# Turning and splitting the raw residual at the first four norms, and applying the tokens' factors at the evictions of the next stage

### Which function is being tuned?

```python
def rmsnorm(x, g):
    xf = x.astype(jnp.float32)
    y = xf * lax.rsqrt(jnp.mean(xf * xf, axis=-1, keepdims=True) + EPS)
    return (y * g.astype(jnp.float32)).astype(x.dtype)

a = rmsnorm(h, attn_norm[i]);  proj = a @ w_in[i]          # norm 0: mixers of block 1
h = h + jnp.concatenate([oa, ob, oc], axis=-1) @ w_out[i]
c = rmsnorm(h, ffn_norm[i])                                # norm 1
h = h + conv_ffn(c, w_gate[i], w_up[i], conv_w[i], conv_b[i], w_down[i])
e = rmsnorm(h, ple_norm[i])                                # norm 2
h = h + jax.nn.sigmoid(e @ w_ple_gate[i]) * (p[i] @ w_ple_proj[i])
...                                                        # norm 3: mixer of block 2
...                                                        # norm 4: the 16384 experts of PEER
```

### What was edited?

At the first four norms the residual is turned as it is, with no factor (`flip`); `AH` and `AL` are made from it with the gain alone (`high`, `lows`). The sums of squares and the factors are found in a task beside the next stage (`stats`), and applied later: in row stages as the `scale` of ScalarE's eviction, in feature stages by a multiplication with `RSR`, the factors along the free axis on all partitions, which two small matmuls (`spread`) make. Half or more of the transposes of norms 1, 2 and 3 are placed inside the stage ahead (`early`), those of norm 0 in two halves around the start of V1; the residual is loaded in halves of columns, and evictions of row stages go column by column. In HG, F, QK1, XB, DT, QK2, Z and QK3 a tile is now built by three matmuls of 256 columns for each of its 16 steps (`plain_unit`) in place of one of 512 and one of 256 (`fm_unit`), so that no ScalarE copy of a half is needed. GU keeps its two halves and gets one more VectorE operation for each of 44 pairs of tiles. Norm 4 stays as it was.

```diff
@@ TensorE
-            def norm(m):
+            def flip(m, g):
+                c = g // 2
                 if m == 0:
-                    e.wait_ge(s_k, 5)
+                    e.wait_ge(s_x[g // 4], 32)
+                    if g >= 4:
+                        e.wait_ge(n_al, 2 * g - 6)
+                elif m == 1:
+                    e.wait_ge(s_add, 12 if g < 4 else 14 if g < 6 else 16)
+                elif m == 2:
+                    e.wait_ge(s_add, 20 if g < 4 else 22 if g < 6 else 24)
+                else:
+                    e.wait_ge(s_pv, 8 if g < 4 else 12 if g < 6 else 16)
+                for k in (2 * g, 2 * g + 1):
+                    for t in range(2):
+                        o = (k % 2) * 256 + t * 128
+                        last = tr(B[TURNED[m][g]][:, o:o + 128], h[:, t, k * 128:(k + 1) * 128])
+                last.then_inc(n_p, 1)
+
+            def spread(m, wait, bank):
+                for _ in range(wait):
+                    yield
+                e.wait_ge(n_v, NV[m] + 6)
+                e.wait_ge(n_al, 16 * m + 16)
+                for t in range(2):
+                    last = mm(B[bank][:, t * 128:(t + 1) * 128], small[:, 12 + t:13 + t].to_broadcast([128, 128]), ident[:, :])
+                last.then_inc(n_p, 1)
+                yield
...
+            def plain_unit(bank, free):
                 def unit(u, i, kh):
                     if kh == 0:
+                        e.wait_ge(*free(i))
+                    w = weights(u)
+                    for kk in range(8):
+                        k = kh * 8 + kk
+                        last = mm3(B[bank(i)][:, 0:256], [a[:, kk * 128:(kk + 1) * 128] for a in w],
+                                   (AH[:, k, :], AL[:, k, :]), k == 0, k == 15)
+                    last.then_inc(s_u, 1)
+                return unit
...
-            norm(0)
-            rows(U["V1"], range(16), 2, tasks, nothing, row_unit(0, 16, act_lhs, *after_norm(0)), nothing)
+            e.wait_ge(s_k, 5)
+            for g in range(4):
+                flip(0, g)
+            tasks.add(spread(0, 10, 7))
+            rows(U["V1"], range(16), 2, tasks, nothing,
+                 row_unit(0, 16, act_lhs, turned(0), lambda ch, j: (n_v, NV[0] + 7) if ch and j == 3 else None), nothing,
+                 lambda ch, n: flip(0, 4 + n) if ch == 0 and n < 4 else None)
...
+            def early(m, at):
+                return lambda ch, n: [flip(m, n - at), flip(m, n - at + 1)] if ch == 1 and n in (at, at + 2) else None
...
-            norm(1)
+            for g in range(4, 8):
+                flip(1, g)
+            tasks.add(spread(1, 2, 0))
...
             rows(U["WDN"], range(44), 2, tasks, nothing,
-                 row_unit(6, 44, ht_lhs, lambda ch, k: ch or e.wait_ge(f_v[k % 4], 6 * (k // 4) + 6), wdn_free), nothing)
+                 row_unit(6, 44, ht_lhs, lambda ch, k: ch or e.wait_ge(f_v[k % 4], 7 * (k // 4) + 7), wdn_free), nothing,
+                 early(2, 4))
...
-            norm(2)
-            rows(U["PL"], range(16), 2, tasks, nothing, row_unit(10, 16, act_lhs, *after_norm(2)), nothing)
-            norm(3)
-            rows(U["V2"], range(16), 1, tasks, nothing, row_unit(12, 16, act_lhs, *after_norm(3)), nothing)
+            rows(U["PL"], range(16), 2, tasks, nothing,
+                 row_unit(10, 16, act_lhs, turned(2), lambda ch, j: (s_pp, 8) if ch else (n_al, 48)), nothing, early(3, 4))
+            tasks.add(spread(3, 8, 7))
+            rows(U["V2"], range(16), 1, tasks, nothing,
+                 row_unit(12, 16, act_lhs, turned(3), lambda ch, j: (n_al, 50 + 2 * j)), nothing,
+                 lambda ch, n: [flip(3, 4 + 2 * n), flip(3, 5 + 2 * n)] if n < 2 else None)
@@ ScalarE
+            def high(m, g):
+                e.wait_ge(n_p, NP[m] + g + 1)
+                for k in (2 * g, 2 * g + 1):
+                    act(AH[:, k, :], B[TURNED[m][g]][:, (k % 2) * 256:(k % 2) * 256 + 256], ACT.Copy,
+                        scale=col(GAIN[m], k)).then_inc(n_ah, 1)
...
             def ev_v1(ch, t, c, u):
                 half_done(ch, t, c, u)
-                cp(V1[:, t, hcol(2 * ch + c)], B[4 * ch + 2 * t + c]).then_inc(s_v1, 1)
+                if (ch, t, c) == (0, 0, 0):
+                    e.wait_ge(n_v, NV[0] + 6)
+                act(V1[:, t, hcol(2 * ch + c)], B[4 * ch + 2 * c + t], ACT.Copy,
+                    scale=small[:, 12 + t:13 + t]).then_inc(s_v1, 1)
@@ VectorE
-            def summed(o, y, bank):
-                e.wait_ge(s_half, y + 1)
-                tt(o, o, bank[0:o.shape[0], 0:256], ALU.add).then_inc(s_sum, 1)
+            def scaled(o, u, bank):
+                e.wait_ge(s_u, u)
+                tt(o, bank[0:o.shape[0], 0:256], RSR[0:o.shape[0], :], ALU.mult).then_inc(s_sum, 1)
...
                 tt(p2, p2, BP2[3 - n][:, :, 0:256], ALU.add).then_inc(v, 1)
+                if i == 0:
+                    e.wait_ge(n_v, NV[1] + 7)
+                e.wait_ge(v, 7 * r + 1)
+                tt(p2, p2, bm(RSR, 2), ALU.mult).then_inc(v, 1)
```

More of the change, by code:

```diff
@@ L109, in fm_tiles, with rows @@
         tasks.tick()
-def rows(u0, ks, halves, tasks, need, unit, ev):
+def rows(u0, ks, halves, tasks, need, unit, ev, after=None):
     u = u0
@@ L119, in rows @@
             u += 1
+            if after is not None:
+                after(ch, n)
             tasks.tick()
-        for t in range(2):
-            for c in range(2):
+        for c in range(2):
+            for t in range(2):
                 ev(ch, t, c, u)
@@ L671, in rs_rows, with add_h @@
                 act(w, o, ACT.Square).then_inc(a, 1)
-            def add_h(H, t, c, u, i):
+            def add_h(i, t, c, junk):
                 e.wait_ge(s_add, i)
-                if (t, c) == (0, 2):
-                    expln()
-                square(B[BANKS[H][2 * t + c % 2]], h[:, t, hcol(c)], t, c).then_inc(n_sq, 1)
+                e.wait_ge(n_sq, i - 1)
+                square(junk, h[:, t, hcol(c)], t, c).then_inc(n_sq, 1)
             e.dma_start(cols[:, 0:NCOL], colsd).then_inc(s_c, 16)
[L681 to L685, removed]
+            e.wait_ge(s_c, 16)
+            for g in range(4):
+                high(0, g)
+                if g < LA:
+                    hi(g)
             def ev_v1(ch, t, c, u):
                 half_done(ch, t, c, u)
-                cp(V1[:, t, hcol(2 * ch + c)], B[4 * ch + 2 * t + c]).then_inc(s_v1, 1)
-            rows(U["V1"], range(16), 2, tasks, nothing, unit, ev_v1)
+                if (ch, t, c) == (0, 0, 0):
+                    e.wait_ge(n_v, NV[0] + 6)
+                act(V1[:, t, hcol(2 * ch + c)], B[4 * ch + 2 * c + t], ACT.Copy,
+                    scale=small[:, 12 + t:13 + t]).then_inc(s_v1, 1)
+            tasks.add(stats(0, 4, [(t, c) for c in range(4) for t in range(2)],
+                            lambda t, c: junk[:, t * 2048 + c * 512:t * 2048 + c * 512 + 512], True))
+            rows(U["V1"], range(16), 2, tasks, nothing, unit, ev_v1,
+                 lambda ch, n: high(0, 4 + n) if ch == 0 and n < 4 else None)
             e.wait_ge(s_lb, 1)
             act(small[:, 16:20], small[:, 16:20], ACT.Exp).then_inc(s_lba, 1)
-            def half(o, i, u, bank):
-                e.wait_ge(s_u, u)
-                cp(o, bank[0:o.shape[0], 256:512]).then_inc(s_half, 1)
             def gate(p):
@@ L829, in _ @@
             rows(U["WO1"] + 16, order1[8:16], 2, tasks, need1, unit,
-                 lambda ch, t, c, u: add_h(4 + ch, t, 2 * ch + c, u, 9 + 4 * ch + 2 * t + c))
+                 lambda ch, t, c, u: None if ch + c == 2 else add_h(9 + 4 * ch + 2 * c + t, t, 2 * ch + c, M[:, 0:512]))
             tasks.drain()
-            norm(1, False)
+            e.wait_ge(s_u, U["GU"])
+            for g in range(8):
+                high(1, g)
+            tasks.add(stats(1, 0, [(0, 3), (1, 3)], lambda t, c: B[1], False))
             ht = set()
@@ L872, in _ @@
-            cp(pth[:, :], PT).then_inc(s_pth, 1)
+                 lambda ch, t, c, u: add_h(17 + 4 * ch + 2 * c + t, t, 2 * ch + c, JK2), down)
             def ev_pp(ch, t, c, u):
                 half_done(8 + ch, t, c, u)
[L876 to L880, removed]
+                cp(PP[:, t, hcol(2 * ch + c)], B[BANKS[8 + ch][2 * c + t]]).then_inc(s_pp, 1)
@@ L882, in ev_ple, with embed @@
+            def embed(ch, n):
+                if ch == 1:
+                    high(2, 4 + 2 * n)
+                    high(2, 5 + 2 * n)
+            rows(U["PP"], range(2), 2, tasks, nothing, unit, ev_pp, embed)
+            tasks.add(stats(2, 0, [], None, True))
             def ev_ple(ch, t, c, u):
+                if (ch, t, c) == (1, 1, 1):
+                    e.wait_ge(s_u, u)
+                    for g in range(4):
+                        high(3, g)
                 half_done(10 + ch, t, c, u)
-                act(SG[:, t, hcol(2 * ch + c)], B[BANKS[10 + ch][2 * t + c]], ACT.Sigmoid).then_inc(s_sg, 1)
@@ L885, in ev_ple @@
[L885 to L894, removed]
```

(121 more changed lines are left out.)

228 lines of the change are left out of this document (121 added, 107 removed).

### Where does the old version spend its time?

One profiled execution on the slowest core, in us unless ns is written; L12 is line 12 of the kernel. 1 busy time (PEld: TensorE's weight loads), 2 busy tenths in 40 slices (PEclk: granted clock), 3 DMA queues, 4 the chain that ended last, 5 costly groups with the idle time before them and its releaser, 6 DMA issues.

```text
span 3134.0 us, 41700 instructions
## 1 busy us (share of the span) xinstructions
PE 3036.6 (97%) x16450; PEld 2642.3 (84%) x16450; DVE 2297.1 (73%) x3417; ACT 1703.2 (54%) x2558; POOL 465.7 (15%) x316
## 2 busy tenths in 40 slices
PE   7999999999999999989999899989999999999999
PEld 6888777888888887778787689989999998888887
DVE  4467666666666444557766579999998898999996
ACT  5455555444444344555456545569995555555554
POOL 1000000000000000000000000122223323666551
PEclk9999999999999999999999999999999999999999
DMA  5653444555555555545344556778889999999996
GB/s 185 191 164 128 130 158 156 188 186 186 187 187 189 192 193 183 162 155 187 122 136 147 175 176 218 253 261 289 293 289 346 354 363 355 404 392 385 380 391 240
DMA packets 198915, 726.65 MB, mean 232 GB/s; under 512 B 22209, under 2 KB 22337, under 8 KB 197953
## 3 DMA queue, kind: packets, MB, share of 16 engines
q1 hardware_dynamic: 160992, 585.44, 54.7%
q0 software_dynamic: 37360, 136.79, 12.0%
q10 hardware_dynamic: 368, 1.75, 0.2%
HBM read 719.24 MB, written 4.19 MB: 231 GB/s over the span
## 4 chain that ended last, share of the span: by engine, by line
PE 89%; DVE 5%; ACT 3%; DMA 2%; issue 1%; ACTq 0%; DVEq 0%
PE b L1974 88%; DVE wlo L1206 2%; DMA raw<-in_dn 2%; ACT ar L605 1%; DVE ar L1195 1%; ACT whi L609 1%; DVE ar L1203 1%; PE b L1982 1%; DVE aa L1203 0%; DVE hsb L1883 0%; ACT oh L605 0%; ACT aa L605 0%; ACT L612 0%; ACT b L606 0%; ACT ar L606 0%
## 5 line engine op out<-in xcount | busy, mean ns | idle before, releaser
L1206 DVE TENSOR_TENSOR wlo<-raw,whi 128x1024 fp32r<-128x1024 f32 x1030 | 1251.6, 1222 | 518.9 <-ACT whi L609 515.9
L1974 PE MATMUL b<-aa,whi 128*128 128x512 f32 (+1 forms) x4896 | 1600.3, 385 | 5.8 <-DVE wlo L1206 5.6
L609 ACT ACTIVATE whi<-raw 128x1024 fp32r<-128x1024 f32 x1030 | 1078.2, 1055 | 647.9 <-DMA raw<-in_up 169.1
L1974 PE MATMUL b<-aa,wlo 128*128 128x256 f32 (+1 forms) x4896 | 1266.3, 269 | 0.0
L1974 PEld LDWEIGHTS b<-aa,whi 128*128 128x128 f32 x4896 | 903.5, 188 | 129.0 <-issue 9.0
L1974 PEld LDWEIGHTS b<-aa,wlo 128*128 128x128 f32 x4896 | 927.8, 190 | 19.7 <-issue 4.1
L1974 PE MATMUL b<-whi,aa 128*128 128x512 f32 x1152 | 372.3, 401 | 21.3 <-DVE aa L1206 17.5
L1974 PE MATMUL b<-whi,asb 128*128 128x512 f32 x1092 | 366.0, 389 | 0.4 <-DVE ex L1195 0.4
L609 ACT ACTIVATE ar<-b 128x512 f32<-128x512 f32 (+4 forms) x193 | 92.4, 486 | 393.4 <-PE b L1974 381.9
L595 POOL DMA_INDIRECT aaf<-in_up,ex x128 | 265.8, 2077 | 167.2 <-DVE aaf L1203 163.8
L1974 PE MATMUL b<-wlo,asb 128*128 128x512 f32 x728 | 283.2, 389 | 0.0
(11 more groups left out here) (167 smaller groups left out, 2635.6 us busy)
## 6 DMA issues: line engine op xcount, KB each, us to landing
raw<-in_dn SPq DMA_DIRECT2D x256, 512.0 KB, 5.4
raw<-in_up SPq DMA_DIRECT2D x182, 512.0 KB, 6.9
raw<-in_wgu SPq DMA_DIRECT2D x176, 512.0 KB, 4.6
raw<-in_wdn SPq DMA_DIRECT2D x88, 512.0 KB, 4.7
raw<-in_w1fm SPq DMA_DIRECT2D x74, 512.0 KB, 4.2
raw<-in_w2fm SPq DMA_DIRECT2D x74, 512.0 KB, 3.8
raw<-in_wo SPq DMA_DIRECT2D x64, 512.0 KB, 3.7
hsb<-in_up SPq DMA_DIRECT2D x44, 512.0 KB, 7.3
```

The costliest lines, as they stand in the source:

```text
L609: return e.activation(o, i, ACT.Copy)
L1206: return e.tensor_tensor(o, a, high.bitcast(F32), ALU.subtract)
L1974: return e.matmul(o, l, r, start=start, stop=stop)
```

### What were the times without the change?

| | before |
|---|---|
| median of 3 runs | 3138.28 us (3136.28 to 3139.29) |
| the profiled execution | 3135.87 us |
| its span | 3134.0 us |
| TensorE busy | 3036.6 us (97%) |
| TensorE weight loads busy | 2642.3 us (84%) |
| VectorE busy | 2297.1 us (73%) |
| ScalarE busy | 1703.2 us (54%) |
| GpSimd busy | 465.7 us (15%) |
| mean DMA | 232 GB/s |
| granted TensorE clock, mean | 0.989 |

### What did the forecast say?

TensorE, busy 97% of the span, was taken to bound the kernel. Gains of 10, 8, 9 and 10 us at four norms plus 3 us of clock summed to 40 us: 3098 us, range 3084 to 3114.

### Faster or slower?

Change in run time: -1.2%.

| | before | after |
|---|---|---|
| median | 3137.28 us (4 runs, 3134.97 to 3139.29) | 3097.44 us (4 runs, 3095.86 to 3104.26) |
| ratio | | 0.9877, 95% interval 0.986 to 0.9895 |
| the profiled execution, its span | 3135.87 us, 3134.0 us | 3095.86 us, 3093.9 us |
| TensorE busy | 3036.6 us (97%) | 3034.1 us (98%) |
| ScalarE / VectorE busy | 1703.2 / 2297.1 us | 1669.2 / 2318.7 us |

The account below looks back on a forecast made before the run.

Parts of the forecast that it names:

- Idle time at the norms is what can be won: First four norms: TensorE idles 16.4, 6.8, 10.1 and 9.4 us, on the path since nothing else fills it.
- 50 to 55 us said to stand open: Idle time at the first four norms plus roughly 12 us of low-part waits; not all of it was expected won.
- the roughly 12 us of waits for low parts of the activations: Counted as open at the first four norms, out of 17.5 us of such waits in the whole kernel.
- The clock gives back 3 us: Granted clock only 0.83 to 0.94 around the first four norms; fewer gaps should return 3 us.
- Terms by norm: 10, 8, 9, 10 us: Gains expected at the first, second, third and fourth norm; with 3 us for the clock, 40 us.
- The third norm's term: Around the third norm, 10.1 us idle; transposes turned inside the stage ahead were to gain 9 us.
- a gap of 3 us: Second norm: first tile needs 16 low parts in 5.6 us, VectorE takes 0.41 us each; gap stays, gain 8 us.
- Half of the transposes inside the stage ahead: Third and fourth norms turned inside the stage ahead, 9 and 10 us; second's last four groups follow the last sum, 8 us.
- "64 transposes of a norm" and 1.1 us for a group of four: Transposes stay on TensorE, now between matmuls where they filled gaps; four groups, 1.1 us each, enter the first stage.
- Three matmuls of 256 columns are free: Tiles built from 512 plus 256 columns: 256-column starts 0.12 us apart, half of 0.24, so no cost expected.
- The rival by which a weight load of 0.19 us could not hide behind 256 columns: Triples take 0.57 instead of 0.35 us, 1184 times; kernel ends near 3355 us; chance of any slower result 0.04.

### Why was the prediction right?

Forecast were 3098 us within 3084 to 3114; measured were 3097.44 us, a ratio of 0.9877. **The main cause is that TensorE no longer waits at a norm for the tokens' factors before it turns the activations.** Two versions of the changed kernel, with this wait and the work it waits for put back at the first, second and fourth norm and without, and the transposes at the same places in both, took 3123.05 and 3097.45 us, 25.6 us apart (four runs each; an estimate from their intervals is 25.6 give or take 7). By their traces it is 9.7 us at the first norm, 7.5 us at the second and 8.3 us at the fourth. At the first norm the version with the wait also waits for the whole residual and loads a table behind that, so that its first transposes start 4.2 us later than in the kernel before; without that, the wait accounts for an estimated 21 us of the 39.8 us gained, still the largest part.

- **Idle time at the norms is what can be won.** Right. Before, transposes stood 14.9, 5.4 and 8.5 us behind ScalarE at three norms; after, those waits are gone. In the four stretches with these norms (the start to HG, WO1 to GU, WDN to PL, PL to XB) TensorE's idle time fell by some 32 us, from 48.9 to 17.2. Wrong was one item of the 50 to 55 us said to stand open: the roughly 12 us of waits for low parts of the activations are not at these norms. They stand in the output projections of the mixers, and 15.5 of their 17.5 us are still there. The forecast sum does not use them.
- **The clock gives back 3 us.** Right in kind, too small in size. With the wait put back 32 transposes of the second norm took 6.38 us at a granted clock of 0.57, without it 3.66 us at 1.00; in the kernel before and in the changed one the clock of the 30 us at the second norm was 0.89 and 1.00. These 2.7 us are inside the 25.6 us. The four stretches with the norms became 39.4 us shorter in the traces, of which some 32 us are idle time; the difference, an estimated 8 us, goes with work that ran faster: by the granted clock the time at 1.2 GHz in them fell from 36 to 9 us, part of it idle. TensorE ran at 1.2 GHz behind gaps of 4.6, 7.8 and 3.7 us and at 2.4 GHz where it came from running matmuls or from a gap of 2.0 us. The Trainium skill says the same in "TensorE: Matmul & The Clock Gate", section "What's actually happening": the array's default state is throttled, and activity releases it. By that rule, the trace agrees.
- **Terms by norm: 10, 8, 9, 10 us and 3 us for the clock, 40 in all.** The lead of the changed kernel over the kernel before grew by 9.6, 9.0, 12.5 and 8.4 us from one end to the other of the stretches with the four norms, 39.5 us with what the clock gave. The sum held, the terms less so: 37 us of idle time were forecast and some 32 won, 3 us of clock and some 8 won. That the time hit 3098 us to within 1 us is luck as well: the mixers' first stages cost 4.2 us that the sum had at nothing, and 4.4 us came back in the stretch of the fifth norm and behind it, where the change did not set out to win anything (1.8 and 2.6 us). The third norm's term was too small, because the 4.8 us wait for the embedding operand was booked as idle time of the norm, while it is a part of its own: with the early load of that operand alone the kernel before took 3130.5 us, 7 us less. The second norm was expected to keep a gap of 3 us and kept none; the fourth kept one of 3.7 us.
- **Half of the transposes inside the stage ahead.** The prediction gave the third and fourth norm more for it than the second. That step did not hold for the fourth: with the transposes of the second and fourth norm behind the stage ahead, and no wait, the kernel took 3097.45 us, the same. Sixteen transposes cost TensorE some 2 us at either place (1.91 us behind the stage, twice 1.04 us inside it), and behind the stage they fill a gap in which VectorE splits: 2.0 us of it are left in place of 3.7.
- **"64 transposes of a norm" and 1.1 us for a group of four** were wrong. There are 32 (256 tokens by 2048 features in squares of 128), and at full clock eight take 1.04 us; 1.10 us is what the first four took in the kernel before, where TensorE still ran at its slower speed. The four groups that moved into the first stage lengthened it by 2.3 us, where 4.4 us had been reckoned with.
- **Three matmuls of 256 columns are free.** Nearly, and not quite. The starts of 0.12 and 0.24 us, rounded, hid 7 ns: a step takes 0.360 us in place of 0.353 (0.236 and 0.117). Alone in the kernel before, this part made it slower by 0.11% (0.01% to 0.22%), 3 us; it cost 4.2 us in the first mixer's stages and was covered in the second's, where TensorE's idle time fell from 9.1 to 4.5 us. The rival by which a weight load of 0.19 us could not hide behind 256 columns did not come about. The Trainium skill, in the same page under "Back-to-back issue gap", gives N / 2.4 + 2.5 ns for the isolated gap of a matmul of N columns at the full clock, and says that for a stream of weight loads and matmuls it is too little at small N and too much at large N. By that formula a step would be an estimated 328 ns in place of 325; the traces show 360 and 353, so that both the step and the price of splitting it are larger here than by the formula.

What stays open: with the wait at three norms put back, the kernel was still 14.5 us faster than the one before. The early load of the embedding operand makes 7 us of that and the three-matmul steps take 3 us, so that some 10 us were not isolated. In them are the third norm without the embedding operand (12.5 us less the 6.9 us of the early load at the same place, 5.6 us) and the copies that are no longer scaled. The last 2.6 us of the 40.0 us between the two traces lie in stages whose code did not change, and within what this stretch varies by from run to run (1325.4 to 1330.5 us).

### What carries over to other kernels?

A factor that is constant along the contraction can be applied at the eviction of the next product, so its whole chain of small operations (sum, logarithm, exponential, refinement) leaves the critical path: book the idle time in front of the first dependent matmul, and add what the lower clock costs behind it. Fill the gaps that remain, here VectorE's split behind the stage, with transposes, rather than moving these ahead into a stage that TensorE already fills. When a wait near the place is released by something else, as the embedding operand was, count it as a change of its own.

### What was not expected of the hardware?

- A matmul of 256 columns with a weight load of its own starts 0.120 us behind another such; beside a 512-column one, the pair takes 0.353 us. In the row stages a 512-column matmul starts every 0.227 us (three of them from 31.10 to 31.78 us in the trace before). Splitting one 512-column matmul into two of 256 with the same weights cost 7 ns. What inside TensorE takes them was not looked into.
- At the start TensorE waited 7.7 us for the first 1 MB of the residual, and its first matmul started at 13.89 us behind the first unit of weights, which landed at 11.41 us behind the 2 MB of the residual in the same queue. That queue, not the norm, sets the beginning now, as the chain of waits of the changed kernel shows (start, length, what):

```profile
2.82 8.59 DMA raw<-in_w1v
11.41 0.02 issue
11.43 1.07 ACT whi L617
12.50 0.02 issue
12.52 1.24 DVE wlo L1239
13.76 0.14 issue
13.89 4.42 PE b L2061 x12
```
